# Units of weights moved around norm turns, head roots and attention ends in a two-block fp32 layer stack

**Trace summary.** How to read it: one execution, slowest core, us unless ns; L and a number is a source line. 1 busy time by engine, 2 the same in 40 slices (tenths; PEclk the granted TensorE clock), 3 DMA queues, 4 the chain that set the end, 5 groups by cost and what they waited for, 6 DMA issues and landing times. The chain is left out here.

```text
span 2506.5 us, 41868 instructions
## 1 busy us (share of the span) xinstructions
PE 2365.7 (94%) x16709; PEld 2209.4 (88%) x16709; DVE 967.2 (39%) x1434; ACT 1048.0 (42%) x1328; POOL 2067.3 (82%) x1940
## 2 busy tenths in 40 slices
PE   6999998989998899999999999999999998999998
PEld 6989997768997799899898899999999987989876
DVE  5026664553252344022031031632735455245442
ACT  3344445554335333333333333444333334344543
POOL 6988886766785679999999998788997897866576
PEclk9999999999998999999999999999999999999999
DMA  5654444353453445656555655454465456533343
GB/s 180 193 169 149 146 142 126 118 185 118 153 167 118 134 136 185 200 176 194 188 182 189 197 171 182 156 181 156 137 203 168 152 185 190 166 121 118 118 133 119
DMA packets 206872, 401.15 MB, mean 160 GB/s; under 512 B 10498, under 2 KB 20996, under 8 KB 205828
## 3 DMA queue, kind: packets, MB, share of 16 engines
q1 hardware_dynamic: 206724, 399.04, 49.5%
HBM read 396.92 MB, written 2.10 MB: 159 GB/s over the span
## 5 line engine op out<-in xcount | busy, mean ns | idle before, releaser
L594 POOL TENSOR_TENSOR w_low<-ring,w_high 128x512 fp32r<-128x512 f32 (+3 forms) x1872 | 2057.6, 1131 | 416.8 <-ACT w_high L1143 401.6
L1143 ACT ACTIVATE w_high<-ring 128x1024 fp32r<-128x1024 f32 (+2 forms) x760 | 786.8, 1039 | 1325.8 <-PE bank L627 1301.6
L627 PE MATMUL bank<-x_high,w_high 128*128 128x256 f32 x3972 | 1154.6, 291 | 59.7 <-issue 19.7
L627 PE MATMUL bank<-x_low,w_high 128*128 128x256 f32 x3972 | 1136.4, 286 | 0.0
L627 PE MATMUL bank<-x_high,w_low 128*128 128x256 f32 x3972 | 1136.1, 286 | 0.0
L627 PEld LDWEIGHTS bank<-x_high,w_high 128*128 128x128 f32 x3972 | 772.5, 194 | 77.7 <-issue 43.4
L627 PEld LDWEIGHTS bank<-x_low,w_high 128*128 128x128 f32 x3972 | 773.0, 195 | 2.6 <-issue 2.2
L627 PEld LDWEIGHTS bank<-x_high,w_low 128*128 128x128 f32 x3972 | 772.0, 194 | 0.1
L627 PE MATMUL bank<-w_high,hidden 128*128 128x512 f32 x768 | 236.5, 389 | 0.0
L627 PE MATMUL bank<-w_high,x_high 128*128 128x512 f32 x416 | 171.1, 411 | 15.5 <-DVE proj L1664 5.9
L627 PEld LDWEIGHTS bank<-w_high,hidden 128*128 128x128 f32 x768 | 144.0, 188 | 29.7
(11 more groups left out here) (287 smaller groups left out, 1977.8 us busy)
## 6 DMA issues: line engine op xcount, KB each, us to landing
ring<-in_w_in SPq DMA_DIRECT2D x64, 1024.0 KB, 5.5
ring<-in_w_up SPq DMA_DIRECT2D x64, 1024.0 KB, 5.3
ring<-in_w_down SPq DMA_DIRECT2D x64, 1024.0 KB, 5.1
ring<-in_w_out SPq DMA_DIRECT2D x48, 1024.0 KB, 5.1
ring<-in_a_w_in SPq DMA_DIRECT2D x32, 1024.0 KB, 5.1
ring<-in_b_w_in SPq DMA_DIRECT2D x32, 1024.0 KB, 5.2
ring<-in_w_kv SPq DMA_DIRECT2D x24, 1024.0 KB, 5.2
ring<-in_w_mem_kv SPq DMA_DIRECT2D x16, 1024.0 KB, 5.1
```

What stands on the lines that cost most here:

```text
L594: last = pool.tensor_tensor(w_low[:, u % UNITS, part], ring[:, u // 2, first:first + n], w_high[:, u % UNITS, part], ALU.subtract)
L627: mm = pe.matmul(out, lhs, rhs, start=start and n == 0, stop=stop and n == 2, skip_group_check=True)
L1143: act.activation(w_high[:, u % UNITS, 0:n], ring[:, u // 2, r0 * g.width:r0 * g.width + n], ACT.Copy)\
```

**Starting point.**

| what | before |
|---|---|
| median of 3 runs | 2509.72 us (2509.21 to 2511.16) |
| profiled execution, its own time | 2508.24 us |
| span in its profile | 2506.5 us |
| TensorE matmuls busy | 2365.7 us (94%) |
| TensorE weight loads busy | 2209.4 us (88%) |
| GpSimd busy | 2067.3 us (82%) |
| ScalarE busy | 1048.0 us (42%) |
| VectorE busy | 967.2 us (39%) |
| mean granted TensorE clock | 0.977 |

**Task.**

```python
h = h + hybrid_mixer(rms_norm(h, norm_mix[l]), w_in[l], lb_all[l], hgrn_onorm[l],
                     attn_qnorm[l], attn_knorm[l], w_out[l])
h = h + memory_cross_attention(rms_norm(h, norm_cross[l]), rms_norm(mem, mem_norm[l]),
                               wq_x[l], wk_x[l], wv_x[l], wo_x[l], xq_norm[l], xk_norm[l])
h = h + sqrelu_mlp(rms_norm(h, norm_mlp[l]), w_up[l], w_down[l])
...
h = pool_layer(h, mem, norm_g[layer], a_w_in[layer], a_w_pool[layer],
               a_pool_scale[layer], mem_norm_g[layer], w_mem_kv[layer], w_out[layer])
...
shared = nsa_shared_kv(h, kv_norm_g, w_kv, cmp_pe, cmp_w1, cmp_w2, positions)
h = nsa_layer(h, mem, positions, norm_g[layer], b_w_in[layer - n_a],
              mem_norm_g[layer], w_mem_kv[layer], w_out[layer], shared)
return rmsnorm(h, final_g)
```

**Modification.** It touches the order of work on all four engines, at these places:

- At a norm turn ScalarE makes two more units (TURN_UNITS) ahead of the fourth square, and two fewer ahead of the root.
- Among head roots, half of the units that stood behind the Exps now stand between Ln and Exp. For the second batch of the mixer's heads the Exps and VectorE's multiplies move into the turning of the second memory's rows.
- Two units (TRAIL) that stood beside each of three attentions (DSA, CROSS, NSA with MEM1) are put behind it, and VectorE splits the attention's output in pieces, each as soon as the units that still read the old operand tiles are used.
- The cross attention's output goes into operand tiles 8 to 11 in place of 0 to 3, so VectorE writes the MLP's first operand tiles before the product that reads the attention's output has ended. The cross heads get ten units in place of eight.
- TensorE waits for the last turned rows after the first step's units in place of before them.

No arithmetic is added or left out.

```diff
@@ -368,6 +368,10 @@
         BESIDE_MEM0 = units_of("pool_in")[:16]
         LEAD = 4
+        TURN_UNITS = 2
+        TRAIL = 2
         LEAD_FROM = (0, 0, 0, 1, 2, 2, 3, 4, 4)
         ROPED = 2
@@ -383,7 +387,9 @@
         BESIDE_MIX_HEADS = units_of("cross_k", "cross_v")
         BESIDE_DSA = units_of("mem_k0", "mem_v0")
         BESIDE_CROSS = units_of("mem_k1", "mem_v1")
-        CROSS_HEADS = 8
+        CROSS_HEADS = 10
+        CROSS_Y = 8
         BESIDE_CHAINS = ("gate_q_k", "idx_q", "attn_v", "cross_k", "cross_v", "mem_k0", "mem_v0", "cross_q", "mem_k1",
                          "mem_v1", "pool_zm", "nsa_zq", "nsa_qm", "nsa_zm")
@@ -815,14 +821,18 @@
                 if first <= n - 3 < end:
                     weigh_values(n - 3)
-            def attend(which, units=()):
+            def attend(which, units=(), trail=()):
                 for n, beside in enumerate(side_by_side(units, len(which) + 3)):
                     for name, k in beside:
                         one_unit(name, k)
+                    if n == 0:
+                        pe.wait_ge(rows_kept, turned[0])
                     if which[0] + n == MEM1[0]:
                         pe.wait_ge(evacuated, PLAN["nsa_qm"].g0 + 1)
                     attend_step(which, which[0] + n)
+                for name, k in trail:
+                    one_unit(name, k)
             product("hgrn_qf", features_unit, operand, made=x_made["mix"], sums=norm_sum)
             product("hgrn_v", tokens_unit, operand)
@@ -927,6 +937,8 @@
                     for k, beside in enumerate(steps):
                         for name, u in beside:
                             one_unit(name, u)
+                        if k == 0:
+                            pe.wait_ge(rows_kept, turned[0])
                         if k < BATCH:
                             head_sum(first + k)
@@ -937,7 +949,6 @@
                     turn_row(n)
                     for name, u in units[LEAD_FROM[n]:LEAD_FROM[n + 1]]:
                         one_unit(name, u)
-                pe.wait_ge(rows_kept, turned[0])
             turned_memory(BESIDE_MIX_HEADS, 1)
@@ -946,7 +957,7 @@
             pe.wait_ge(head_logs, len(MIX_PAIRS))
             turned_memory(BESIDE_DSA, 2)
             pe.wait_ge(head_normed, 8)
-            attend(DSA, BESIDE_DSA[LEAD:])
+            attend(DSA, BESIDE_DSA[LEAD:-TRAIL], BESIDE_DSA[-TRAIL:])
             product("mix_out", features_unit, operand, made=x_made["mix_y"])
@@ -955,13 +966,13 @@
             turned_memory(BESIDE_CROSS, 2)
             heads(CROSS_PAIRS, BESIDE_CROSS[LEAD:CROSS_HEADS])
             pe.wait_ge(head_normed, 12)
-            attend(CROSS, BESIDE_CROSS[CROSS_HEADS:])
+            attend(CROSS, BESIDE_CROSS[CROSS_HEADS:-TRAIL], BESIDE_CROSS[-TRAIL:])
             g = PLAN["cross_out"]
             pe.wait_ge(x_ready, x_made["cross_y"] + 1)
             for u in range(8):
                 if u % 2 == 0:
                     group_free(g.g0 + u // 2)
-                features_unit(g, g.b0, u, pair_of(g.g0 + u // 2), operand, 0, 4)
+                features_unit(g, g.b0, u, pair_of(g.g0 + u // 2), lambda kt: operand(CROSS_Y + kt), 0, 4)
             def add_down_rows(j, pair):
@@ -1113,7 +1124,7 @@
                 if n in H_TURN_AFTER:
                     turn_h(H_TURN_AFTER.index(n))
             pe.wait_ge(rope_done, len(ROPE_TURNS))
-            attend(range(NSA[0], MEM1[-1] + 1), BESIDE_NSA[ROPED:])
+            attend(range(NSA[0], MEM1[-1] + 1), BESIDE_NSA[ROPED:-TRAIL], BESIDE_NSA[-TRAIL:])
             product("out1", tokens_unit, operand, made=x_made["nsa_y"])
@@ -1154,7 +1165,7 @@
                 g = PLAN[name]
                 turns, first = g.blocks - 1, 4
                 if root:
-                    high(4)
+                    high(4 if PLAN[name].b0 == 0 else 4 - TURN_UNITS)
                     root()
                     high(4)
                     turns, first = g.blocks - 2, 12
@@ -1178,6 +1189,8 @@
             def norm_squared(name=None, squares=scratch):
                 for c in range(4):
+                    if name and c == 3:
+                        high(TURN_UNITS)
                     if name:
                         act.wait_ge(evacuated, PLAN[name].g0 + c + 1)
                     act.activation(squares[:, c * 1024:c * 1024 + 1024],
@@ -1200,7 +1213,7 @@
                 act.activation(tok_rstd[:, 2:4], tok_rstd[:, 0:2], ACT.Sqrt, scale=1.0 / D, bias=eps_col[:, 0:1])\
                    .then_inc(rows_squared, 1)
-            def heads(pairs, units, rows=None):
+            def heads(pairs, units, rows=None, late=None):
                 for first, steps in batches(pairs, units):
                     batch = range(first, first + BATCH)
@@ -1210,6 +1223,7 @@
                         act.activation(head_sq[:, n % 2, :], pair_tile(norm_pairs[n][0]), ACT.Square)\
                            .then_inc(head_squares, 1)
                         high(len(beside))
+                    last = len(steps[BATCH])
                     for n in batch:
                         act.wait_ge(head_sums, n + 1)
                         if n >= BATCH:
@@ -1220,18 +1234,29 @@
                         act.wait_ge(rows_squared, 3)
                         then(act.activation(tok_rstd[:, 2:4], tok_rstd[:, 0:2], ACT.Ln, scale=1.0 / D,
                                             bias=eps_col[:, 0:1]))
+                    high(last - last // 2)
+                    if rows == first:
                         act.activation(tok_rstd[:, 4:6], tok_rstd[:, 2:4], ACT.Exp, scale=-0.5).then_inc(rows_squared, 1)
-                    act.wait_ge(head_logs, first + BATCH)
-                    for n in batch:
-                        act.activation(head_roots[:, n % BATCH, :], head_roots[:, n % BATCH, :], ACT.Exp, scale=-0.5)\
-                           .then_inc(head_root, 1)
-                    high(len(steps[BATCH]))
+                    if first == late:
+                        high(last // 2)
+                        continue
+                    head_exps(batch)
+                    high(last // 2)
+            def head_exps(batch):
+                act.wait_ge(head_logs, batch[-1] + 1)
+                for n in batch:
+                    act.activation(head_roots[:, n % BATCH, :], head_roots[:, n % BATCH, :], ACT.Exp, scale=-0.5)\
+                       .then_inc(head_root, 1)
             turned = [KT // 2]
-            def rows_high_parts(cols):
+            def rows_high_parts(cols, late=()):
                 for n in range(KT // 2):
+                    if late and n == 3:
+                        head_exps(late)
                     m = turned[0]
                     act.wait_ge(rows_turned, m + 1)
                     for c in range(2):
@@ -1337,9 +1362,10 @@
                     act.activation(idx_relus[:, m % 2, :], bank[4 + m % 2][:, 0:3 * P], ACT.Relu).then_inc(idx_relu, 1)
             rows_high_parts(G_MEM)
-            heads(MIX_PAIRS, BESIDE_MIX_HEADS[LEAD:], MIX_PAIRS[0])
-            rows_high_parts(G_M2A)
-            attend(DSA, BESIDE_DSA[LEAD:])
+            heads(MIX_PAIRS, BESIDE_MIX_HEADS[LEAD:], MIX_PAIRS[0], MIX_PAIRS[BATCH])
+            rows_high_parts(G_M2A, MIX_PAIRS[BATCH:])
+            attend(DSA, BESIDE_DSA[LEAD:-TRAIL])
+            high(TRAIL)
             high_parts("mix_out")
@@ -1348,7 +1374,8 @@
             rows_high_parts(G_M2B)
             act.wait_ge(evacuated, PLAN["mem_k1"].g0)
             heads(CROSS_PAIRS, BESIDE_CROSS[LEAD:CROSS_HEADS])
-            attend(CROSS, BESIDE_CROSS[CROSS_HEADS:])
+            attend(CROSS, BESIDE_CROSS[CROSS_HEADS:-TRAIL])
+            high(TRAIL)
             high_parts("cross_out")
@@ -1411,7 +1438,8 @@
                    .then_inc(h_kept, 1)
             high(36 - done)
             high(ROPED)
-            attend(range(NSA[0], MEM1[-1] + 1), BESIDE_NSA[ROPED:])
+            attend(range(NSA[0], MEM1[-1] + 1), BESIDE_NSA[ROPED:-TRAIL])
+            high(TRAIL)
             act.wait_ge(evacuated, PLAN["out1"].g0)
             act.activation(pair_tile(52, 4), pair_tile(52, 4), ACT.Silu).then_inc(silu_ready, 1)
             for j in range(4):
@@ -1541,7 +1569,10 @@
             def split_tiles(name, sources, n=4):
                 for c, t in enumerate(sources):
-                    split(pair_tile(t, n), flat(x_high, n * c, n), flat(x_low, n * c, n)).then_inc(x_ready, 1)
+                    split_tile_group(t, c, n)
+            def split_tile_group(t, c, n):
+                split(pair_tile(t, n), flat(x_high, n * c, n), flat(x_low, n * c, n)).then_inc(x_ready, 1)
             normed = [0]
@@ -1635,9 +1666,12 @@
                     dve.tensor_copy(flat(hT, 2 * n, 2), bank[5 + m % 3][:, :]).then_inc(rows_kept, 1)
                     turned[0] += 1
-            def operand_rows(name, cols):
+            def operand_rows(name, cols, late=()):
                 for n in range(KT // 2):
+                    if late and n == 4:
```

(50 more changed lines are left out.)

**Forecast.** The prediction took TensorE, busy 94% of the span, as the bound: 36 us gained at seams, 12 us lost, 4 us from the clock, 28 us in sum. It forecast 2482 us, between 2466 and 2499.

**After the run.** New time over old: 0.9968, so close to no change.

The changed kernel took 2501.38 us (2495.67 to 2504.95), against 2509.72 us before, each the median of five runs: a ratio of 0.9968, 95% interval 0.9954 to 0.9981. That is 8 us faster, where 28 us were forecast. The profiled execution took 2504.95 us, the slowest of its five, with a span of 2503.2 us, so its stretches show less of a lead than the median.

The account below looks back on a forecast made before the run.

Parts of the forecast that it names:

- The last attention: At the last attention's end, where TensorE idles 5.2 us at a clock of 0.66, 5 us return.
- the forecast's 12 us for the whole kernel: Loss over the whole kernel: attention steps left without a unit, delayed Exps and waits that merely move cost 12 us.
- thinner attention steps: Slower case, about 2516 us, chance 0.04: thinner attention steps and Exps moved into row turns cost more than seams return.
- Clock: The clock of 0.87 and 0.66 after gaps should recover partly, another 4 us gained.
- Norm turns: At norm turns, two units ahead of the fourth square bridge waits for low parts, 22.1 us in all; 10 us gained.
- Head roots, turned rows and the mixer's attention: Units between Ln and Exp and behind the mixer's attention return about 9 us; hiding the rows' wait in heads, 2 us.
- The forecast's 14.0 us of idle time: TensorE's idle time the view calls issue, around the head roots and the end of the mixer's attention.
- the rows' wait: Wait for turned rows, 4.7 us: hidden only in the heads, as the attention's first step has no unit; 2 us gained.
- The cross attention: One more unit and the trailing two return about 6 us at the heads' end and split; earlier MLP operand, 4 us.
- the wait for the MLP's operand: TensorE is idle 5.7 us in that slice; the operand can start earlier, 4 us gained.

**Why the prediction was wrong.**

The forecast said faster, and it was; it said 28 us, and 8 us were measured, outside the range of 2466 to 2499 us. The main cause is one step: that two units of weights moved from beside the last attention to behind it would give back 5 us of its end, while all attention steps left without a unit, together with delayed Exps and moved waits, would cost 12 us in the whole kernel. With that part alone taken back the kernel took 2489.5 us in place of 2501.4 us, so it cost about 12 us net (15 us by the ratios to the kernel before).

- **The last attention: wrong sign.** The forecast looked at the idle time behind the attention (5.2 us in a slice of 10 us; the whole wait is 5.7 us) and did not work out which steps inside it become empty. Spread by whole-number division, 36 units over 43 steps leave every sixth step empty, and as items come in threes, those steps, but for the last, always score a compressed branch, the one with the least work. Six waits of about 1.6 us stand there in place of four of 1.1 to 1.3 us, and the clock was 0.83 over the 10 us behind each. The attention took 191.9 us in place of 185.3 us although 5.7 us of work had left it: 4.3 us are more idle time and 8.0 us the clock. These 12.3 us alone use up the forecast's 12 us for the whole kernel. With the same 36 units and the seven empty steps put by hand, mostly on other branches, the attention took 181.0 us and the kernel 2489.7 us, no better than with all units beside the attention. With the kernel before alone and its empty steps put on compressed branches, the kernel was 4.4 us slower. The forecast had named thinner attention steps as its way to end slower; they did act here, though not enough to turn the whole.
- **Clock: 4 us were to come back, and the last attention lost 8.0 us to it.** The mean over the span was 0.977 before and 0.975 in the changed kernel's profiled execution, as it rose around the cross attention (0.89 to 0.97) and fell in the two last stretches (0.99 to 0.96, and 0.96 to 0.94). The Trainium skill, page TensorE: Matmul & The Clock Gate, section "A second HAM failure mode: psum-queue depth-cycling", says of another kernel that frequent micro-idles between groups of matmuls make the clock swing between its levels, and that throughput is lost to this. The trace agrees: 0.93 with the waits on every sixth step, 0.97 with as many empty steps elsewhere.
- **The wait behind the attention: mostly turned into others.** In the changed kernel VectorE splits two groups of the attention's output first, and reads the trailing product out only at 2405.3 us; ScalarE waits 5.85 us for that ahead of a Silu and makes no units meanwhile, so TensorE then waits 2.8 us for low parts and 1.4 us at the splits, where it waited 5.7 us before.
- **Norm turns (two units made ahead of the fourth square): 10 us forecast, 7.4 us measured, nearly all at one turn.** The forecast took 10 us out of a total of 22.1 us of waits for low parts without placing them; about half of these do not lie at turns, and at the turns the two large ones are 3.6 and 4.5 us. Without the extra units 5.5 us return at the turn to the cross query product, where the wait of 3.6 us stood. At the turn to the compressed keys 4.5 us for low parts became 5.0 us for the folded squares, because VectorE ran slower while GpSimd worked on the extra units, and no time was won there.
- **Head roots, turned rows and the mixer's attention: 11 us forecast, 5.5 us measured** with that part taken back (3 us by the ratios). The forecast's 14.0 us of idle time hold 2.4 us behind the mixer, ahead of the cross heads, and 1.9 us right behind the last index score; both stayed. The end of the mixer's attention gave its 4.6 us, but among the head roots waits moved: 2.35 us for rows and 2.6 us for a square became one of 6.7 us for the square. What bounds that place is a load, not ScalarE's roots: the weights of the cross values wait in the queue behind the second memory's rows, which may overwrite the first memory's only once these are turned. From the start of the last turn to the head sum behind the wait 13.9 us pass in both kernels (503.38 to 517.28, and 507.51 to 521.37), so a wait removed in between comes back at its end. As the forecast said, the rows' wait ahead of the attention's first step stayed (2.35 us before, 2.4 us after).
- **The cross attention: the size was met, its terms were not.** 10 us were forecast, 6 for the ends of the heads and of the attention and 4 for the MLP's operand. Taken back, this part cost 13.6 us (10.5 us by the ratios), and 8.8 us in the traces between the mixer's last residual and the MLP's. The split's wait of 4.4 us went as said and the heads' 5.9 us became 4.7, but the wait for the MLP's operand fell by 1.1 us and not 4 (5.7 to 4.6 us), and four new waits of 1.1 to 1.2 us came; a clock that held better gave 2.1 us. That the sum came out is in part luck.

**What to carry to other kernels.**

When fillers are taken out of a pipelined loop, work out which steps become empty: a spacing that shares a factor with the loop's pattern puts every hole on the same kind of step, here the one with least of its own work. A wait at the end of a fixed chain, here a load behind another load, is not shortened by work moved ahead of it; find what ends last before a wait is booked as gain. And a total of waits by releaser is worth nothing for a seam until each wait is placed in time.

**What the runs showed of the hardware.**

The clock fell behind short waits. In the last attention each of nine waits of 1.58 to 1.65 us, 27 us apart in the changed kernel and 40 us apart in the kernel before with its empty steps on compressed branches, was followed by 10 us at a granted clock of 0.83. Waits of 0.9 to 1.1 us left 1.00, and at 1.26 us both were seen in one trace. The waits of 1.6 us all stand at steps that score a compressed branch, with little other work on TensorE, so the length of the wait and the thin step are not told apart. In the part ahead of the change, where code and waits are the same, the clock of one slice was 1.00 before and 0.71 after (0.67 to 0.80 in the six other traces), and the first change was reached 2.6 us later, which is not the change's doing. The slice in the kernel before, and the same one after:

```profile
430.00:440.00 10.00, 9.89 (x45) 6.89 (x44) 2.13 (x3) 9.02 (x10) 2.82 (x4) 1.00 0.01 2
```

```profile
430.00:440.00 10.00, 10.00 (x34) 7.53 (x35) 2.32 (x4) 6.28 (x7) 0.80 (x2) 0.71 0.01 2
```

VectorE's time for one and the same operation tripled while GpSimd subtracted. From the timelines of the changed kernel (start, us; two operations each):

```profile
1913.71 2.96 DVE L1587 SCALAR_TENSOR_TENSOR x_low<-hT,gains,x_high 128x256 fp32r<-128x256 f32 x2
...
1919.31 0.88 DVE L1587 SCALAR_TENSOR_TENSOR x_low<-hT,gains,x_high 128x256 fp32r<-128x256 f32 x2
```

```profile
1913.66 5.46 POOL L600 TENSOR_TENSOR w_low<-ring,w_high 128x512 fp32r<-128x512 f32 x4 [1.19 <-ACT w_high L1154]
```

The pair took 2.96 us beside GpSimd's unit and 0.88 us after it. The Trainium skill, page GPSIMD Engine Reference, section "Specifications", says that GpSimd's interfaces to the on-chip memory are shared with VectorE, with contention from operations with two inputs there; this pair has two, and the trace agrees. Here the extra units at a norm turn delayed the sum of the residual by about 4 us (36.9 us after the one ahead of it, against 32.8 us).
